# Moving the S5 window products, their turns and the output products by a step, and a PSUM wait inside a projection step

## The edit

Windows 6 and 7 move from n = 29 and 30 to 28 and 29. The eight output products move from n = 31..38 to 30..37. Turns 0 and 1 move from n = 20 and 21 to 21 and 22. TensorE's wait for the eviction of the third gate job (`own_order(2)`, the bank that is n = 3 of job 5) moves from ahead of job 5 into its first step: there banks 0 to 2 are multiplied for both row tiles first, and bank 3 last, behind the wait.

```diff
-WINDOW_AT = {window_at(n): j for j, n in enumerate((18, 19, 21, 23, 25, 27, 29, 30))}
-M3_AT = {window_at(n): j for j, n in enumerate((31, 32, 33, 34, 35, 36, 37, 38))}
-TURN_AT = {window_at(n): j for j, n in enumerate((20, 21, 23, 26, 27, 29, 30, 31))}
+WINDOW_AT = {window_at(n): j for j, n in enumerate((18, 19, 21, 23, 25, 27, 28, 29))}
+M3_AT = {window_at(n): j for j, n in enumerate((30, 31, 32, 33, 34, 35, 36, 37))}
+TURN_AT = {window_at(n): j for j, n in enumerate((21, 22, 23, 26, 27, 29, 30, 31))}
...
-                    if job == 5:
-                        pe.wait_ge(own_taken, own_order(2))
                     if job >= 3:
                         pe.wait_ge(u_taken, job - 2)
...
                 order = [(k, n) for n in range(4) for k in range(2)] if last else [(k, n) for k in range(2) for n in range(4)]
+                if job == 5 and i == 0:
+                    order = [(k, n) for k in range(2) for n in range(3)] + [(k, 3) for k in range(2)]
                 for at, (k, n) in enumerate(order):
...
                     bank = bank_of[n]
+                    if job == 5 and i == 0 and (k, n) == (0, 3):
+
+                        pe.wait_ge(own_taken, own_order(2))
```

## What the kernel has to compute

```python
h = rms_norm(x, norm_pre)                      # x: (1, 1024, 2048) float32
proj = h @ w_in                                # 2048 x 8192
u_s, z_s, q, k, v, z_r, gl_s, gl_r = jnp.split(proj, SPLIT_IDX, axis=-1)
y_s = s5_mixer(u_s, ...) * silu(z_s)           # 64 groups: u -> complex diagonal state (64) -> y, GELU, GLU
y_r = retention(q, k, v) * silu(z_r)           # 8 heads, chunks of 64
m = sigmoid(gl_s) * (y_s @ w_proj_s5) + sigmoid(gl_r) * (y_r @ w_proj_ret)
x = x + rms_norm(m @ w_out, norm_post)
# in s5_mixer, with ab = exp(lam * step), bb = f * b:
#   x_t = ab * x_(t-1) + bb @ u_t ;  y_t = Re(c @ x_t) + d * u_t
```

## Where the time went without the edit

| | |
|---|---|
| median of 3 runs | 766.0 us (764.71 to 822.73) |
| profiled execution | 759.64 us, span of its slowest core 757.8 us |
| cores in it | 742.9 to 757.8 us |
| TensorE matmul busy | 710.4 us, 94% of the span |
| VectorE busy | 526.4 us, 69% |
| ScalarE busy | 414.3 us, 55% |
| granted TensorE clock, slowest core | 0.977 |
| HBM traffic | 253 GB/s over the span |

### Its profile

How to read it: one execution, slowest core, us unless ns; L and a number is a source line. 1 busy time by engine, 2 the same in 40 slices (tenths; PEclk the granted TensorE clock), 3 DMA queues, 4 the chain that set the end, 5 groups by cost and what they waited for, 6 DMA issues and landing times.

```text
span 757.8 us, 9267 instructions; the slowest of 8 cores (742.9 to 757.8 us)
## 1 busy us (share of the span) xinstructions
PE 710.4 (94%) x3522; PEld 579.4 (76%) x3522; DVE 526.4 (69%) x562; ACT 414.3 (55%) x510; POOL 128.5 (17%) x236
## 2 busy tenths in 40 slices
PE   8999999999799899999979989979988999989995
PEld 5888877888688787888858868768766887777863
DVE  4542599595498786343687796896993255979976
ACT  4564753534133553497848845636563346757764
POOL 4888880000000000110100000000411000102100
PEclk9999999999999999999999999999999999999999
DMA  8689656579269989879895947749796869999993
GB/s 258 230 266 298 238 176 204 187 221 255 86 173 300 310 266 315 284 262 301 274 342 159 303 154 217 255 165 317 206 318 238 250 202 320 335 322 340 329 329 133
DMA packets 71373, 192.06 MB, mean 253 GB/s; under 512 B 23456, under 2 KB 23584, under 8 KB 71072
## 3 DMA queue, kind: packets, MB, share of 16 engines
q1 hardware_dynamic: 62144, 162.19, 67.9%
q0 software_dynamic: 6016, 21.40, 8.8%
q10 hardware_dynamic: 3168, 7.87, 2.6%
HBM read 174.13 MB, written 17.30 MB: 253 GB/s over the span
## 4 chain that ended last, share of the span: by engine, by line
PE 60%; DVE 17%; DMA 15%; ACT 4%; issue 3%; ACTq 0%; SPq 0%; DVEq 0%; POOL 0%; POOLq 0%
PE psum L1613 18%; PE psum L1615 17%; PE psum L1614 17%; DMA raw<-in_wstream 7%; DVE rests L1198 4%; DMA raw<-in_xrow 3%; DMA more_raw<-in_wstream 2%; PE psum L1823 2%; PE psum L1845 2%; ACT heads L921 2%; DMA raw<-in_xT 2%; DMA m_ring<-m3d 1%; DVE mt L1412 1%; DVE state L1184 1%; DVE state L1300 1%
## 5 line engine op out<-in xcount | busy, mean ns | idle before, releaser
L1198 DVE TENSOR_TENSOR rests<-raw,heads 128x1024 fp32r<-128x1024 f32 x224 | 268.3, 1222 | 167.8 <-ACT heads L921 166.1
L921 ACT ACTIVATE heads<-raw 128x1024 fp32r<-128x1024 f32 x224 | 233.4, 1051 | 209.1 <-PE psum L1615 104.5
L1613 PE MATMUL psum<-heads,x_hi 128*128 128x512 f32 x360 | 145.5, 404 | 14.3 <-DVE rests L1198 12.5
L1614 PE MATMUL psum<-heads,x_lo 128*128 128x512 f32 x360 | 142.4, 395 | 0.0
L1615 PE MATMUL psum<-rests,x_hi 128*128 128x512 f32 x360 | 142.1, 395 | 0.0
L1613 PE MATMUL psum<-x_hi,heads 128*128 128x512 f32 x256 | 102.2, 399 | 3.0 <-DVE rests L1198 1.9
L1615 PE MATMUL psum<-x_lo,heads 128*128 128x512 f32 x256 | 100.5, 392 | 0.0
L1614 PE MATMUL psum<-x_hi,rests 128*128 128x512 f32 x256 | 100.5, 392 | 0.0
L1613 PEld LDWEIGHTS psum<-heads,x_hi 128*128 128x128 f32 x360 | 68.7, 191 | 33.9 <-DVE rests L1198 16.0
L1615 PEld LDWEIGHTS psum<-rests,x_hi 128*128 128x128 f32 x360 | 68.8, 191 | 14.9
L1614 PEld LDWEIGHTS psum<-heads,x_lo 128*128 128x128 f32 x360 | 68.9, 191 | 13.3
(11 more groups left out here) (242 smaller groups left out, 1023.0 us busy)
## 6 DMA issues: line engine op xcount, KB each, us to landing
raw<-in_wstream SPq DMA_DIRECT2D x208, 512.0 KB, 6.9
more_raw<-in_wstream SPq DMA_DIRECT2D x32, 512.0 KB, 18.0
raw<-in_xrow SPq DMA_DIRECT2D x28, 512.0 KB, 6.1
raw<-in_xT SPq DMA_DIRECT2D x16, 512.0 KB, 5.9
turned<-u_stage SPq DMA_DIRECT2D x16, 256.0 KB, 5.9
m2d<-m_stage ACTq DMA_DIRECT2D x8, 512.0 KB, 3.0
m3d<-m_stage POOLq DMA_DIRECT2D x8, 512.0 KB, 9.1
u_ring<-turned POOLq DMA_DIRECT2D x8, 512.0 KB, 8.5
```

Of the source, the lines that this page charges most:

```text
L921: A.activation(heads[:, n % HEADS_RING, 0:tiles, :], src[:, 0:tiles, :], ACT.Copy).then_inc(head_ready, 1)
L1198: V.tensor_tensor(rests_of[raw_place(e)][:, 0:tiles, :], src[:, 0:tiles, :], hi[:, 0:tiles, :], ALU.subtract).then_inc(rest_ready, 1)
L1613: T.matmul(bank, a_hi, b_hi, start=first, stop=False)
L1614: T.matmul(bank, a_lo, b_hi, start=False, stop=False)
```

## Expected

TensorE bounds the kernel where the change acts, idling only at a few waits. Turn waits and slow clock 5.5 + 1.9 = 7.4 us plus gate wait 1.4 make 8.8 of 766.0, so 757.2; with a microsecond given back 758, range 753 to 765.

## Timing with the edit

Run time went down by 1.6%.

| | before | after |
|---|---|---|
| median | 766.48 us (4 runs) | 753.89 us (4 runs, 752.7 to 754.45) |
| ratio after / before, 95% interval | | 0.9841 [0.9818, 0.9865] |
| profiled execution | 759.64 us | 753.68 us |
| span of the slowest core | 757.8 us | 751.9 us |
| mean of the eight cores' spans in it | 750.2 us | 747.3 us |

The kernel became 1.6% faster, about 12 us. The highest run of the kernel before (822.73 us) is not in the ratio: every kernel here has executions in which some cores show a lower granted clock and the time is some per cent longer, and the ratio goes by the others alone. The profiled execution of the kernel before was quicker than its timed runs that count for the ratio (764.71 to 766.96 us), so the two profiles differ by only 6 us.

The account below looks back on a forecast made before the run.

Parts of the forecast that it names:

- This step of the forecast: Late turns at 184.04 to 204.91 us: windows 6 and 7 built one step sooner are ready before TensorE asks.
- The slow clock behind the pauses: Turns after the two late waits: 3.56 and 2.23 us against 1.97 undisturbed, as the clock falls; 1.9 us more.
- three turn waits: State-input window turns (L1823): TensorE waits three times for VectorE's last addition in a window, 5.5 us together, all returned.
- The gate wait: Second k job: six of eight first-step products, about 4 us, run ahead of the gate eviction wait; 1.4 us goes.
- The given-back microsecond: Stretch behind the turns: VectorE is busy 42.86 of 50 us, so a microsecond is allowed for it to give back.
- The feared chain of such pauses: Near the third input job's big eviction: weight splits queue behind output products, TensorE pauses several times, clock falling; about 770 us.
- fill the place that window 7 leaves: VectorE's steps: output products take window 7's old place, nothing is added; no separate gain was given.

Follow-up runs that it names:

- second comparison: The changed kernel, unedited, timed again beside the kernel before; ratio 0.9889 [0.97, 1.0077].

## Afterwards

### Why the prediction was right, and where its terms were off

The forecast was 758 us, from 8.8 us of removed waits and slow matmuls less 1 us given back, with a range of 753 to 765. The measured 753.89 us lies in the range, near its low end: 12 us were gained, and the traces explain 7 to 8 of them. That this is the forecast's 7.8 us is partly luck, since its terms were off in both directions.

**Main cause.** A turn is TensorE's work on one of the eight state-input windows, which VectorE builds. TensorE waited for the last two windows, which VectorE built in a closed loop: turn 5 ends, ScalarE empties it, VectorE splits a weight tile and then builds the window for the next turn. Building windows 6 and 7 one step sooner took them out of the loop. With the windows and output products alone moved, turn 5 to turn 7 took 14.9 us on all eight cores, where it took 20.6 and 19.7 us (medians of the cores) in two profiles of the kernel before. That is 4.8 to 5.7 us of the 7.7 to 8.4 us that the whole change gains between the first norm matmul and the first state-input step (212.4 us against 220.1 and 220.8; 213.4 in a second profile of the changed kernel). The windows alone, moved without the output products, gave the same 14.9 us. This step of the forecast was right: the pause ahead of turn 6 was 2.2 us on all cores and the one ahead of turn 7 1.3 to 2.2 us, and both went.

**The slow clock behind the pauses, forecast at 1.9 us.** The forecast took the turns of 3.56 and 2.23 us behind the two pauses, against 1.97 us undisturbed, for time lost to a lower clock. This step was read from the slowest core alone and was too general. In the stretch 186:208 of the first profile the granted clock was 0.92 on cores 0, 1, 2, 3 and 7, but 1.00 on cores 4, 5 and 6, which had the same 2.2 us pauses. Cores 0 and 4 of the kernel before: turn 6 in the chain (start us, us), then 192:204 and 194:196 (us, busy us by engine, clock, DMA share, GB/s):

```profile
192.72 3.91 PE psum L1823 x16
192.00:204.00 12.00, 9.36 (x40) 8.05 (x40) 5.50 (x7) 2.34 (x4) 0.00 (x0) 0.86 0.27 103
194.00:196.00 2.00, 2.00 (x10) 2.00 (x9) 0.00 (x0) 0.00 (x0) 0.00 (x0) 0.50 0.03 8
```

```profile
193.80 2.24 PE psum L1823 x16
192.00:204.00 12.00, 8.01 (x42) 6.67 (x43) 6.79 (x8) 2.35 (x4) 0.00 (x0) 1.00 0.36 129
194.00:196.00 2.00, 2.00 (x17) 2.00 (x17) 0.00 (x0) 0.00 (x0) 0.00 (x0) 1.00 0.15 55
```

On core 0 the turn behind the first pause took 3.91 us, most of it at a granted clock of 0.50, half of the full 2.4 GHz. On core 4 it took 2.24 us at 1.00. The five slow cores needed 2.96 to 3.91 us for it, 0.7 to 1.7 us more than the other three, and in the second profile of the kernel before only one core of eight was slow there. The 2.23 us of the turn behind the second pause was no slow clock either: on the forecast's own core the granted clock was 1.00 in it. A turn behind a pause took some 0.3 us more than an undisturbed one at full clock too. So the clock term was 0 on some cores and 0.7 to 1.7 us on others, and the pauses cost 0.4 us more at full clock (19.7 us against 14.9 and the two pauses of 2.2). The Trainium skill, "TensorE: Matmul & The Clock Gate", Part 1, says that the gate has only two states, a half and a full clock; the trace agrees in this stretch, with 0.50 and 1.00. Behind the touched stretch a third level shows: in the second profile of the kernel before core 0 was granted 0.81 from 420 to 440 us.

**The first turn.** The forecast counted three turn waits as 5.5 us together and expected the first turn's share to go when that turn stands a step later. On the slowest core the three were 1.47, 2.20 and 1.86 us. With turns 0 and 1 alone a step later, the time from the first norm matmul to turn 5 was 88.7 us instead of 89.9 and 90.2. It gained 1.2 to 1.5 us and nothing came back: mechanism and size were right.

**The gate wait, forecast at 1.4 us.** With this wait alone moved behind six of the eight products of the step, turn 7 to the state input took 108.9 us instead of 110.1 and 110.4. It gained 1.2 to 1.5 us. On the cores of the first profile of before the wait was 0.84 to 1.50 us. The mechanism and the size were right.

**The given-back microsecond.** The forecast allowed 1 us for VectorE to give back. The whole change needs 109.5 us from turn 7 to the state input where the kernel with the gate wait alone moved needs 108.9: about 0.6 us came back, as a wait for weight splits near 250 us on five of eight cores, 0.55 to 1.2 us each. The three cores without it needed 108.4 to 108.8 us. A wait at that place stood on four cores of before, too, but the sooner windows seem to make it more frequent: in the four profiles with windows 6 and 7 moved 24 of 32 cores have one, in the four without 13 of 32. The feared chain of such pauses with a falling clock, to 770 us, did not come.

**What the forecast passed over.** It said of the output products only that they fill the place that window 7 leaves. With windows 6 and 7 moved and the output products left, turn 7 to the state input took 111.7 us, and 110.2 us with both moved. So moving the eight products saved 1.5 us that the sooner windows would have given back (one profile of each). Without that move the last product stands a step nearer to job 5, among the weight splits, and on core 7 TensorE waited 2.7 us there for the gate eviction, against 0.84 us with both moved (1.62 against 0.92 us on average over the cores). The gate eviction that job 5 waits for stood in ScalarE's queue behind a weight tile that came late. The Trainium skill, "PSUM — Partial Sum Buffer", Engine vs sequencer instructions, says that the queues of ScalarE and VectorE are strictly first in, first out. The trace agrees: the eviction started at 286.76 us only behind the tile begun at 285.80, for which ScalarE had waited 2.50 us, though TensorE's matmuls for it had ended at 284.76. That the later output products make this tile late is argued and not isolated.

**Why 12 us were measured and 8 explained.** The parts add up: against the second profile of before, the sooner windows with the output products gained 4.8 us, the later first turns 1.5 and the gate wait 1.2, 7.5 us in all, and the whole change 7.7. No later stretch got shorter: from the first state-input step to the first output product and from there to TensorE's last matmul the first profiles have 252.5 and 175.9 us (before) and 254.3 and 177.2 us (after). In a second comparison the mean of the eight cores' spans fell from 756.8 to 748.9 us, 7.9 us, which is what those parts explain. But the time is that of the slowest core. In the four runs of the changed kernel beside its first comparison the slowest core stood 3.7 to 5.9 us over the mean of the eight (4.7 on average); in the six of the kernel before on the other chip it stood 4.7 to 10.0 us over it (7.3 on average). That would account for 2.6 us more. The granted clock is a likely part of it: in those four runs no core was under 0.971, while in four of those six the slowest core was at 0.938 to 0.956, and in two more runs of the changed kernel, where the slowest core was at 0.924 and 0.952, it stood 11.7 and 5.0 us over the mean. Whether the change itself brings the cores closer together is open: with windows and output products alone moved the slowest core stood 3.5 to 4.7 us over the mean in four runs, against 6.8 to 10.9 us in six of the kernel before on the same chip. All this is argued: the cores' spans in the timed runs of before in the first comparison are not known. The rest, some 2 us, is within the interval of the ratio (10 to 14 us).

### What to carry to other kernels

When a producer's part waits for the consumer's previous turn and is needed by the very next one, two engines work in turns and every round shows as a pause of the engine that bounds the kernel; look for idle time of the producer one step ahead, and build the part there. When work moves forward on a shared in-order engine, move what follows it too, or the gap stays empty and the tail still stands in the way of the next urgent task. Judge a gain of one per cent on eight cores by fixed marks on all cores' timelines and by the mean of their spans; the slowest core adds a spread of several microseconds, and the granted clock of each core belongs beside its span.

### What the runs showed that I had not expected

- Equal pauses did not bring equal clocks. After the same 2.2 us pause five of eight cores of the kernel before had a granted clock of 0.92 over 186:208, and three had 1.00. The next turn took 2.96 to 3.91 us on the former and 2.24 on the latter. In a second profile of the same kernel one core of eight had 0.92 and seven had 1.00.
- The touched stretch repeats well and the rest does not. Norm to state input differed by 0.7 us between two profiles of the kernel before (220.8 and 220.1), and by 1.0 us between two of the changed one. The profiled executions of the kernel before differed by 6 us (759.64 and 765.64), the second with a granted clock of 0.86 to 0.88 on six cores for part of the time behind the stretch.
- In the first profile of the changed kernel no core waited more than 1.21 us for the splits between the first turn and the state input, although on core 2 in 208:258 the DMA share rose from 0.86 to 0.94 and VectorE was busy 44.42 of 50 us.
